# A hybrid attention and expert layer: the first prompt half joins the streams, late v groups get u's buffers, first projection weights and dilated scores are reordered

## The chip, the cores and the metric

The kernel runs on one core of a Trainium2 chip. The metric is the device time of one execution in microseconds. TensorE (PE, with PEld for its weight loads) does the matrix products and the transposes, VectorE (DVE) and ScalarE (ACT) the elementwise work, GpSimd (POOL) mostly issues gathers, and SyncE (SP) issues the other transfers.

## The reference

It is one inference step of a decoder layer in float32, for a prompt of 1024 rows and 32 sample rows (8 sequences of 4) with the same weights. Cut to what matters here:

```python
proj = rmsnorm(x, g_attn) @ w_in                   # q, kv latent, dilated qkv, memory q, gates
# branch 0: latent attention; branch 2: cross-attention into 256 memory rows
# branch 1: dilated window attention, 3 groups of 4 heads of width 64, merged by softmax weights
merged = gates[:, :, 0] * y_mla + gates[:, :, 1] * y_dil + gates[:, :, 2] * y_mem   # y_b = o_b @ w_o_b
h = x + merged @ w_out
def peer(x, w_pq, sub_keys, u_tab, v_tab):         # per block of 128 rows, x = rmsnorm(h)
    q = (xb @ w_pq).reshape(128, 8, 2, 128)
    s = jnp.einsum('thpe,pke->thpk', q, sub_keys)
    s1, i1 = lax.top_k(s[:, :, 0], 16); s2, i2 = lax.top_k(s[:, :, 1], 16)
    best, j = lax.top_k(s1[..., None] + s2[..., None, :], 16)     # 8 x 16 = 128 experts per row
    u = u_tab[eidx]                                # 16384 x 1024 tables
    a = gelu(jnp.einsum('td,tkd->tk', xb, u)) * softmax(best)
    return jnp.einsum('tk,tkd->td', a, v_tab[eidx])
h = h + peer(rmsnorm(h), ...)                      # then a last rmsnorm
```

The updated caches are outputs too; most of their bytes are plain copies of the old rows.

## The kernel before

The program is a row of stages with a barrier after each: the memory rows' norm and projection, the norm of x (`norm_rows`, tag nx), the projection `x @ w_in` (`product_rows`, tag proj, 8 chunks of 436 columns), latents, memory attention, dilated attention (tag dil), latent attention, the merging of the dilated groups (`combine_groups`), and then, for the first 512 prompt rows only, the gates and branch products (`mix_branches`), `merged @ w_out` (tag out), the second norm (tag nh) and the expert scores (`peer_scores`, tag psc). Activations lie transposed in SBUF (features on partitions).

`product_rows` holds two weight buffers. SP loads chunk c + 2 once chunk c's products are done (`load_pairs`). Just ahead of the projection, `keep_old_rows` queues 24 cache copies from DRAM to DRAM on ACT's queue.

A turn of the dilated attention takes 128 queries of one group. Two heads lie in one tile, in its partitions 0 to 63 and 64 to 127. The scores of a tile are 8 products of width 128 with a contraction of 64: `w` is the partition half, `k` the pair of heads, `j` the earlier or the own block of keys. In the trace each product has two records, so a turn shows 16.

The last stage, `peer_experts`, is one long program. Each engine's instructions are merged from streams: a stream yields a due time before each piece of work, and `in_time` emits the pieces in the order of due times. The unit is one gather group, G = 4 gathers of 128 rows x 4 KB. A block of 128 prompt rows has SPAN = 32 u groups and as many v groups; LAST = 8 prompt blocks and one of sample rows make 264 of each. `choose(k)` on DVE picks the experts of block k from S (its scores, loaded by SP), and its last step, the gate, raises `chosen`, for which POOL's first u gathers of the block wait. POOL gathers u rows into `ub` and v rows into `vb`, two places each. The dots of u rows with x run on DVE and the weighted sum of v rows on PE (acc), which raises `v_used`. At due times from 3 on the streams also carry the mix, out, norm and scores of the second prompt half (`prompt_tail_streams`, buffers carved from `arena`), whose transposed x and branch outputs had been stored to DRAM (xT_scratch, oT_scratch); further streams carry the attention of the sample rows.

## Time and profile before

| | |
|---|---|
| runs (us) | 5547.68, 5553.17, 5517.72; median 5547.68 |
| profiled execution | 5544.38 us, span 5542.8 us, mean TensorE clock 0.757 of full |
| busy share of the span | PE 61%, weight loads 30%, DVE 45%, ACT 11%, POOL 38% |
| moved | 1529 MB, of which 1111 MB are gathers |
| first u gather issued at | 2033.98 us |
| last v group done at | 5533.3 us |

The profile describes one execution. Its engine shares are averages over stages that are bound by different things, so the stages are read one by one: the timeline gives each piece of work its start, its length and what ended the idle time before it, and the table of windows gives each stretch its busy time, TensorE clock and transfer rate.

### The profile page before, as it was taken

How to read it: one execution, taken by the hardware profiler on the slowest of the kernel's cores; microseconds unless marked ns; L12 is line 12 of the kernel's file. 1: busy time of each engine (PE TensorE's matmuls, PEld its weight loads, DVE VectorE, ACT ScalarE, POOL GpSimd, SP SyncE). 2: the span in 40 equal slices, each digit the busy share in tenths (PEclk: the TensorE clock that was granted, in tenths of full speed). 3: DMA queues.
4: the chain of work that ended last, by engine and by line, in shares of the span. 5: the costliest groups of instructions: out<-in, count | busy, mean ns of one | idle time of the engine just before them, and what ended most of it. 6: DMA issues, size and time to landing. Idle time of an engine off the chain costs nothing.

```text
span 5542.8 us, 51752 instructions
## 1 busy us (share of the span) xinstructions
PE 3407.9 (61%) x16116; PEld 1643.2 (30%) x16116; DVE 2501.3 (45%) x5969; ACT 585.8 (11%) x1534; POOL 2110.7 (38%) x2221
## 2 busy tenths in 40 slices
...
GB/s 199 259 80 57 165 141 48 66 25 24 124 64 77 111 157 329 335 413 409 381 396 381 369 384 371 366 376 379 310 411 378 405 410 416 408 405 409 398 331 269
DMA packets 648295, 1529.05 MB, mean 276 GB/s; under 512 B 71130, under 2 KB 334778, under 8 KB 645931
## 3 DMA queue, kind: packets, MB, share of 16 engines
...
q14 instruction: 120, 0.98, 0.0%
...
## 4 chain that ended last, share of the span: by engine, by line
DMA 19%; DVE 16%; PE 12%; POOL 9%; issue 6%; SPq 2%; ACT 1%; ACTq 0%; DVEq 0%; POOLq 0%
DMA peer_ub<-in_peer_u,peer_eid 11%; DVE peer_ub L2609 11%; PE peer_acc L2730 6%; POOL peer_ub L2496 5%; DMA peer_vb<-in_peer_v,peer_eidT 4%; POOL peer_vb L2510 4%; PE peer_bank L1235 2%; SPq L1543 1%; DMA scores_scratch<-peer_arena 1%; PE peer_ptu L1268 1%; DMA peer_arena<-in_cache_dil 1%; PE peer_psc L1250 1%; DVE peer_ix L2530 1%; DMA peer_arena<-in_w_out 1%; PE peer_bank L2124 1%
## 5 line engine op out<-in xcount | busy, mean ns | idle before, releaser
L2609 DVE CUSTOM_DVE_ANT_0 peer_ub<-peer_ub,peer_xp 128x1024 f32<-128x1024 f32 x1056 | 1225.9, 1217 | 661.9 <-DMA peer_ub<-in_peer_u,peer_eid 619.5
L2730 PE MATMUL peer_acc<-peer_vb,peer_Z 128*32 128x512 f32 x4224 | 829.5, 927 | 1003.0 <-DMA peer_vb<-in_peer_v,peer_eidT 998.5
L2496 POOL DMA_INDIRECT peer_ub<-in_peer_u,peer_eid x1024 | 994.5, 971 | 987.3 <-DVE peer_act_in L2609 665.8
L2510 POOL DMA_INDIRECT peer_vb<-in_peer_v,peer_eidT x1056 | 1024.6, 970 | 500.7 <-issue 294.2
L2730 PEld LDWEIGHTS peer_acc<-peer_vb,peer_Z 128*32 128x32 f32 x4224 | 149.4, 147 | 1517.6 <-DMA peer_vb<-in_peer_v,peer_eidT 1143.4
L267 PE MATMUL proj_acc<-proj_w,xT 128*128 128x436 f32 x1152 | 427.5, 534 | 98.1 <-DMA proj_w<-in_w_in 96.0
L1235 PE MATMUL peer_bank<-ident,peer_arena 128*128 128x128 f32 x1024 | 215.2, 318 | 214.2 <-DVE peer_arena L1420 164.8
L2514 POOL MEMSET peer_Z<- 128x4096 f32 x1 | 3.5, 3511 | 831.8 <-POOLq L88 831.8
L267 PEld LDWEIGHTS proj_acc<-proj_w,xT 128*128 128x128 f32 x1152 | 220.5, 192 | 304.7 <-issue 300.5
L487 POOL TENSOR_TENSOR lat_ytmp<-lat_y,lat_ytab 128x192 f32<-128x192 f32 x36 | 21.2, 590 | 690.7 <-DMA lat_ytab<-in_rope_dil 688.5
L286 DVE COPY proj_o<-proj_acc 128x436 f32<-128x436 f32 x72 | 44.0, 612 | 482.3 <-PE proj_acc L267 482.3
L1347 ACT COPY peer_arena<-peer_bank 128x256 f32<-128x256 f32 x384 | 134.5, 374 | 903.2 <-PE peer_bank L1232 502.8
L1235 PEld LDWEIGHTS peer_bank<-ident,peer_arena 128*128 128x128 f32 x1024 | 123.6, 156 | 340.7 <-DVE peer_arena L1420 174.8
L2078 PE MATMUL peer_bank<-peer_arena 128*128 128x512 f32 x384 | 182.7, 632 | 50.8 <-DMA peer_arena<-in_w_o_mla 28.2
L1420 DVE COPY peer_arena<-peer_bank 128x256 f32<-128x256 f32 x192 | 81.2, 423 | 290.1 <-PE peer_bank L1235 289.7
L2252 PE MATMUL mix_pg<-xT,mix_wg 128*128 128x512 f32 x384 | 170.8, 598 | 28.4 <-DMA mix_wo<-in_w_o_mem 24.1
L2124 PE MATMUL peer_bank<-peer_arena 128*128 128x512 f32 x256 | 124.5, 643 | 8.7 <-DMA peer_arena<-in_w_peer_q 8.7
L2273 DVE TENSOR_TENSOR mix_pr<-mix_sg,mix_py 128x512 f32<-128x512 f32 x24 | 16.5, 688 | 237.9 <-ACT mix_sg L2265 237.9
L2078 PEld LDWEIGHTS peer_bank<-peer_arena 128*128 128x128 f32 x384 | 77.1, 204 | 153.0 <-issue 153.0
L2634 DVE TENSOR_TENSOR peer_h<-peer_acc,peer_h 128x512 f32<-128x512 f32 x18 | 11.6, 684 | 241.1 <-PE peer_acc L2730 241.1
L2321 PE MATMUL psc_pq<-xT,psc_w 128*128 128x512 f32 x256 | 114.0, 599 | 1.9 <-DMA psc_w<-in_w_peer_q 1.9
L1247 PE MATMUL peer_psc<-peer_arena 128*128 128x256 f32 x128 | 56.6, 532 | 95.0 <-DVE peer_arena L1420 48.8
...
## 6 DMA issues: line engine op xcount, KB each, us to landing
peer_arena<-in_cache_mla ACTq DMA_DIRECT2D x256, 144.0 KB
peer_arena<-in_cache_mla SPq DMA_DIRECT2D x256, 144.0 KB
...
peer_arena<-in_cache_dil SPq DMA_DIRECT2D x144, 128.0 KB, 17.8
peer_vb<-in_peer_v,peer_eidT POOLq DMA_INDIRECT x1056
peer_ub<-in_peer_u,peer_eid POOLq DMA_INDIRECT x1024
...
```

The costliest lines, as they stand in the source:

```text
L267: mm = pe.matmul(acc[n % 2][:, 0:chunk], xT[:, k, t * P:(t + 1) * P], wt[u][:, k, :], start=(k == 0), stop=(k == KD - 1))
L1235: mm = pe.transpose(bank[b][:, at], kv[q % KB][:, bb, g, k * P:(k + 1) * P], r.ident)
L1347: act.copy(dst, bank[b][:, 0:W]).then_inc(copied[b], 1)
L1420: dve.tensor_copy(kT[(i - 1) // 2][:, (i - 1) % 2, :], bank[b][:, 0:W]).then_inc(copied[b], 1)
L2078: mm = pe.matmul(pg[m % 2][:, :], wg[u][:, k, :], xT[:, k, :], start=(k == 0), stop=(k == KD - 1))
L2124: mm = pe.matmul(pg[c % 2][:, :], wq[c % 3][:, k, :], x2T[:, k, :], start=(k == 0), stop=(k == KD - 1))
L2252: pe.matmul(pg[m % 2][:, 0:TH], wg[u][:, k, n % 3, :], xT[:, k, rows], start=(k == 0), stop=(k == KD - 1))
L2321: mm = pe.matmul(pq[c][:, 0:TH], w[u][:, k, :], xT[:, k, c * TH:(c + 1) * TH], start=(k == 0), stop=(k == KD - 1))
L2496: pool.indirect_dma_start(ub[n % RING_U][e][:, :], None, a.peer_u, bass.IndirectOffsetOnAxis(ap=at, axis=0)).then_inc(u_loaded[n % RING_U] ...
L2510: pool.indirect_dma_start(vb[n % RING_V][e][:, :], None, a.peer_v, bass.IndirectOffsetOnAxis(ap=eidT[t % 2][:, token:token + 1], axis=0)). ...
L2609: ins = dve.tensor_tensor_reduce(out=ub[n % RING_U][e][:, :], in0=ub[n % RING_U][e][:, :], in1=xp[:, :], scale=1.0, scalar=0.0, op0=ALU.mu ...
L2730: mm = pe.matmul(acc[c][e * NS:(e + 1) * NS, :], Z[:, e, j, :], vb[n % RING_V][e][:, c * 512:(c + 1) * 512], start=(j == 0), stop=(j == V_ ...
```

## The change

It has four parts. First, `mix_branches`, the products with w_out, the second norm and `peer_scores` of the first prompt half go. `prompt_tail_streams` now runs two passes over the same buffers: pass 0 is the first half, with due times from -100 on, before the experts of block 0; pass 1 is the second half as before. In pass 0 the scores are made for the first block of 128 rows alone (16 items), then for the other three (16 items), so that `choose(0)` can run beside the latter; w_peer_q is loaded twice. The transposed x and the memory branch's outputs of both halves are stored ahead of the dilated attention, the other two branches after the merge, and pass 0 loads them back. Second, from group 236 on the v groups take turns in four places, vb and ub. Third, the first chunk of w_in is loaded ahead of the norm. Fourth, the dilated scores alternate the partition halves. Cut to its core:

```diff
-def product_rows(nc, tag, xT, w, n_cols, chunk, n_tiles, dst, add=None):
+def product_rows(nc, tag, xT, w, n_cols, chunk, n_tiles, dst, add=None, begun=None):
...
                 load_pairs(sp, pairs, s.product_ready, n_tiles, lambda u, c: sp.dma_start(
-                    wt[u][:, :, :], wv[:, :, ds(c * chunk, chunk)]).then_inc(w_loaded[u], 16))
+                    wt[u][:, :, :], wv[:, :, ds(c * chunk, chunk)]).then_inc(w_loaded[u], 16), begun is not None)
...
-                    for w in range(2):
-                        at = slice(w * E, (w + 1) * E)
-                        for k in range(2):
-                            for j, keys in enumerate((kT[(u + 1) % 2], kT[u % 2])):
+                    for k in range(2):
+                        for j, keys in enumerate((kT[(u + 1) % 2], kT[u % 2])):
+                            for w in range(2):
+                                at = slice(w * E, (w + 1) * E)
                                 c = (2 * k + j) * P
                                 mm = pe.matmul(sc[w][:, c:c + P], qT[at, k, :], keys[at, k, :], start=True, stop=True)
-                        mm.then_inc(s.scores_ready, 1)
+                                if k and j:
+                                    mm.then_inc(s.scores_ready, 1)
...
-def prompt_tail_streams(nc, a, r, sb, banks, sems, start, per):
+def prompt_tail_streams(nc, a, r, sb, banks, sems, starts, per):
...
+    PASSES = 2
...
+    items = [(0, c, 0, 1, starts[1] + per * 0.5 * c) for c in range(2 * HP)]
+    items += [(0, c, 1, NB, starts[2] + per * 0.9 * c) for c in range(2 * HP)]
+    items += [(1, c, 0, NB, starts[3] + per * (1.35 * N + 2 + 2.4 * NB + 3 + 1.0 * c)) for c in range(2 * HP)]
+    FIRST = 2 * HP
+    step = lambda i: 0.5 if i < FIRST else 0.9 if i < 2 * FIRST else 1.0
+    start_of = lambda z: starts[3] if z else starts[0]
...
+    def store(sp, i):
+        z, c, t0, t1, _ = items[i]
+        sp.wait_ge(s.scores_copied, i + 1)
+        rows = a.scores[z * TB + t0 * P:z * TB + t1 * P, c, :]
+        sp.dma_start(rows.rearrange("(t p) n -> p t n", p=P), sc[i % 2][:, 0:t1 - t0, :]).then_inc(scores_stored[i % 2], 16)
...
+        for z in range(PASSES):
+            yield start_of(z) - 3 * per
+            if z:
+                for sem in scores_stored:
+                    sp.wait_ge(sem, 8 * 2 * FIRST)
+                sp.wait_ge(s.h_stored, 16 * NB)
+                sp.wait_ge(s.xn_stored, 16 * NB)
+            sp.dma_start(xT, a.xT_h[z]).then_inc(s.loaded, 16)
+            sp.dma_start(oT, a.oT_h[z]).then_inc(s.loaded, 16)
...
+            free = o_at(z, NB - 1) + 2.25 * per
+            mine = of_pass(z)
+            for group in [mine[n:n + 2 * HP] for n in range(0, len(mine), 2 * HP)]:
+                for i in group:
+                    c = items[i][1]
+                    yield max(items[i][4] - 1.9 * step(i) * per, free)
+                    if i - mine[0] >= 3:
+                        sp.wait_ge(s.q_ready, i - 2)
+                    sp.dma_start(wq[i % 3], wqv[:, :, c * QH:(c + 1) * QH]).then_inc(wq_loaded[i % 3], 16)
+                    if i - group[0] >= 4:
+                        store(sp, i - 4)
+                free = items[group[-1]][4] + 1.5 * step(group[-1]) * per
+                yield free
+                for i in group[-4:]:
+                    store(sp, i)
...
+            for t in range(NB):
+                T_ = z * NB + t
+                yield o_at(z, t)
+                if t == 0:
+                    pe.wait_ge(s.wout_loaded, 32 * (z + 1))
+                    pe.wait_ge(s.added, 2 * KD * (z + 1))
+                for c in range(2):
+                    yield o_at(z, t) + 0.6 * c * per
+                    if t:
+                        pe.wait_ge(s.h_ready, 2 * T_ + c - 1)
+                    for k in range(KD):
+                        mm = pe.matmul(pg[c][:, :], mT[:, k, t * P:(t + 1) * P], wo_out[:, c, k, :], start=(k == 0), stop=(k == KD - 1))
+                    mm.then_inc(s.out_ready, 1)
+                    if t and c == 0:
+                        turn(t - 1)
+            yield o_at(z, NB - 1) + 2.2 * per
+            turn(NB - 1)
+            yield o_at(z, NB - 1) + 2.32 * per
+            pe.wait_ge(s.keys_loaded, 16 * (z + 1))
...
+            def queries():
+                for i in mine:
+                    _, c, t0, t1, at = items[i]
+                    yield at
+                    pe.wait_ge(wq_loaded[i % 3], 16 * (i // 3 + 1))
+                    if i == mine[0]:
+                        pe.wait_ge(s.lo_copied, NB * (z + 1))
+                        pe.wait_ge(s.hi_copied, NB * (z + 1))
+                        pe.wait_ge(s.keysT_ready, z + 1)
+                    if i >= 2:
+                        pe.wait_ge(s.qT_ready, i - 1)
+                    for k in range(KD):
+                        mm = pe.matmul(pg[i % 2][:, 0:(t1 - t0) * P], wq[i % 3][:, k, :], x2T[:, k, t0 * P:t1 * P], start=(k == 0), stop=(k == KD - 1))
+                    mm.then_inc(s.q_ready, 1)
+
+            def scores():
+                for i in mine:
+                    _, c, t0, t1, at = items[i]
+                    yield at + 1.1 * step(i) * per
+                    pe.wait_ge(s.qT_ready, i + 1)
+                    if i >= 2:
+                        pe.wait_ge(s.scores_copied, i - 1)
+                    for t in range(t1 - t0):
+                        mm = pe.matmul(py[i % 2][:, t * NK:(t + 1) * NK], qT[i % 2][:, t * P:(t + 1) * P], keysT[:, c % 2, :], start=True, stop=True)
+                    mm.then_inc(s.scores_ready, 1)
...
+    ready = {t: tuple((sem, 8 * n * FIRST) for sem in scores_stored) for t, n in ((0, 1), (1, 2), (NB, 3))}
...
+        half, half_h, half_xn, half_scores = prompt_tail_streams(nc, a, r, carved(arena), (*banks[0], *banks[1:]), prefixed("half_"),
+                                                                 (-100 * UNIT, -41 * UNIT, -31 * UNIT, 3 * UNIT), UNIT)
...
+        v_late = sems("v_late0 v_late1", 0)
+
+
+        LATE = (LAST - 1) * SPAN + 12
+        v_places = [(vb[u], v_loaded[u]) for u in range(RING_V)] + [(ub[u], v_late[u]) for u in range(RING_U)]
+        v_place = lambda n: n % RING_V if n < LATE else (n - LATE) % len(v_places)
+        v_uses = lambda n: sum(v_place(k) == v_place(n) for k in range(n + 1))
...
-                        yield (k - 2) * SPAN + 30
+                        yield (k - 2) * SPAN + 30 if k else -SPAN - 0.3
                         sp.wait_ge(s.chosen, k + CREDIT)
-                        if k == LAST // 2:
-                            for sem, value in half_done:
-                                sp.wait_ge(sem, value)
+                        for sem, value in half_scores.get(k, ()):
+                            sp.wait_ge(sem, value)
...
+                            if LATE + RING_V <= n < LATE + RING_V + RING_U:
+                                pool.wait_ge(own.dotted, LAST * SPAN + U_TURNS(LAST))
+                            elif n >= LATE + RING_V:
+                                pool.wait_ge(own.v_used, n - len(v_places) + 1)
+                            elif n >= RING_V:
                                 pool.wait_ge(own.v_used, n - RING_V + 1)
+                            rows, loaded = v_places[v_place(n)]
...
-                    at = (k - 1) * SPAN
+                    at, pace = (k - 1) * SPAN, 1 if k else 0.5
...
+            with ExitStack() as early:
+                w_in = [early.enter_context(nc.sbuf_tensor(f"w_in{u}", [P, KD, PROJ // 8], F32)) for u in range(2)]
+                w_in_loaded = [nc.alloc_semaphore(f"w_in_loaded{u}") for u in range(2)]
+                for sem in w_in_loaded:
+                    nc.gpsimd.sem_inc(sem, CREDIT)
+                nc.sync.dma_start(w_in[0][:, :, :], a.w_in.rearrange("(k p) n -> p k n", p=P)[:, :, 0:PROJ // 8]).then_inc(w_in_loaded[0], 16)
+                norm_rows(nc, "nx", a.x, a.g_attn, NT, r.ident, xT)
+                n_old = keep_old_rows(nc, a, old_rows_stored)
+                product_rows(nc, "proj", xT, a.w_in[:, 0:PROJ], PROJ, PROJ // 8, NT, a.proj, begun=(w_in, w_in_loaded))
+            nc.clear_and_free_semaphores(w_in_loaded)
+            nc.all_engine_barrier()
...
+                for z in range(2):
+                    half = slice(z * SEQ // 2, (z + 1) * SEQ // 2)
+                    nc.sync.dma_start(a.xT_h[z], xT[:, :, half]).then_inc(half_stored, 16)
+                    nc.sync.dma_start(a.oT_h[z][:, 6:10, :], r.oT_mem[:, :, half]).then_inc(half_stored, 16)
                 dilated_attention(nc, a, r)
                 latent_attention(nc, a, r)
                 combine_groups(nc, a, r)
-            nc.sync.dma_start(a.xT_b, xT[:, :, SEQ // 2:SEQ]).then_inc(half_stored, 16)
-            for src, k0, kk in ((r.oT_mla, 0, 4), (r.oT_dil, 4, 2), (r.oT_mem, 6, 4)):
-                nc.sync.dma_start(a.oT_b[:, k0:k0 + kk, :], src[:, :, SEQ // 2:SEQ]).then_inc(half_stored, 16)
-            mT = own("mT", [P, KD, SEQ // 2])
-            mix_branches(nc, a, r, xT, mT)
-            nc.sync.wait_ge(half_stored, 64)
-            product_rows(nc, "out", mT, a.w_out, D, 512, NTP // 2, a.h[0:SEQ // 2, :], add=a.x[0:SEQ // 2, :])
-        with nc.sbuf_tensor("xT2", [P, KD, SEQ // 2], F32) as xT:
-            norm_rows(nc, "nh", a.h, a.g_ffn, NTP // 2, r.ident, xT, a.xn2)
-            peer_scores(nc, a, r, xT)
+            for z in range(2):
+                for src, k0, kk in ((r.oT_mla, 0, 4), (r.oT_dil, 4, 2)):
+                    nc.sync.dma_start(a.oT_h[z][:, k0:k0 + kk, :], src[:, :, z * SEQ // 2:(z + 1) * SEQ // 2]).then_inc(half_stored, 16)
+            nc.sync.wait_ge(half_stored, 128)
+            nc.all_engine_barrier()
```

SP between the memory rows' product (pmem_w) and the first loads of the norm of x, before:

```order
L239 DMA pmem_w<-in_w_mem_kv 128x8x512 x2
L236 UNCONDITIONAL_BRANCH
L138 UNCONDITIONAL_BRANCH
L141 DMA nx_x<-in_x 128x1024
L143 DMA nx_g<-in_g_attn 128x1024
L141 DMA nx_x<-in_x 128x1024 x2
```

and now:

```order
L240 DMA pmem_w<-in_w_mem_kv 128x8x512 x2
L237 UNCONDITIONAL_BRANCH
L2789 DMA w_in<-in_w_in 128x8x436
L138 UNCONDITIONAL_BRANCH
L141 DMA nx_x<-in_x 128x1024
L143 DMA nx_g<-in_g_attn 128x1024
L141 DMA nx_x<-in_x 128x1024 x2
```

The first chunk of w_in now stands ahead of the loads of x. Behind the norm, where SP issued chunks 0 and 1 (tile proj_w), it now issues chunk 1.

SP at the first load of peer_S (peer_arena are the streams' buffers, peer_S the scores that `choose` reads, scores_scratch the stored scores), before:

```order
L2424 DMA peer_iota<-in_iota 128x16
L2424 DMA peer_g<-in_g_final 128x1024
L2432 DMA peer_S<-scores_scratch 128x2048
L2446 DMA peer_x<-xn_scratch 128x1024
L2432 DMA peer_S<-scores_scratch 128x2048
L2021 DMA peer_arena<-xT_scratch 128x4096
L2022 DMA peer_arena<-oT_scratch 128x5120
L2029 DMA peer_arena<-in_w_in 128x8x128
```

and now:

```order
L2083 DMA peer_arena<-in_w_peer_q 128x8x128
L2035 DMA scores_scratch<-peer_arena 128x128 x5
L2083 DMA peer_arena<-in_w_peer_q 128x8x128
L2353 DMA peer_S<-scores_scratch 128x2048
L2083 DMA peer_arena<-in_w_peer_q 128x8x128 x3
L2366 DMA peer_x<-xn_scratch 128x1024
L2083 DMA peer_arena<-in_w_peer_q 128x8x128
L2035 DMA scores_scratch<-peer_arena 128x3x128
```

Before, all scores are stored by other stages, and the load of peer_S opens the program. Now it stands behind the stores of block 0's last five items, with the weights of the other blocks' items on both sides.

DVE at the end of `choose(0)` (L2266 are the copies of the other blocks' scores, peer_gate raises `chosen`), before:

```order
L2563 TENSOR_TENSOR peer_S<-peer_partf,peer_iota 128x2048
L2565 TENSOR_TENSOR peer_S<-peer_S,peer_ixf 128x2048
L2566 TENSOR_REDUCE peer_num<-peer_S 128x128
L2563 TENSOR_TENSOR peer_S<-peer_partf,peer_iota 128x2048
L2565 TENSOR_TENSOR peer_S<-peer_S,peer_ixf 128x2048
L2566 TENSOR_REDUCE peer_num<-peer_S 128x128
L2570 SCALAR_TENSOR_TENSOR peer_ef<-peer_num 128x128
L2572 CAST peer_eid<-peer_ef 128x128
L2574 TENSOR_REDUCE peer_sm<-peer_ex 128x8
L2576 RECIPROCAL peer_sm<-peer_sm 128x8
L2578 TENSOR_TENSOR peer_gate<-peer_ex,peer_sm 128x128
```

and now:

```order
L2266 COPY peer_arena<-peer_psc 128x384
L2487 TENSOR_TENSOR peer_S<-peer_partf,peer_iota 128x2048
L2489 TENSOR_TENSOR peer_S<-peer_S,peer_ixf 128x2048
L2490 TENSOR_REDUCE peer_num<-peer_S 128x128
L2266 COPY peer_arena<-peer_ptu 128x384
L2494 SCALAR_TENSOR_TENSOR peer_ef<-peer_num 128x128
L2496 CAST peer_eid<-peer_ef 128x128
L2498 TENSOR_REDUCE peer_sm<-peer_ex 128x8
L2500 RECIPROCAL peer_sm<-peer_sm 128x8
L2502 TENSOR_TENSOR peer_gate<-peer_ex,peer_sm 128x128
L2266 COPY peer_arena<-peer_psc 128x384
L2266 COPY peer_arena<-peer_ptu 128x384
```

The same steps now share the queue with the sixteen copies of the other blocks' scores: the piece begins with the thirteenth, and the gate stands behind the fourteenth.

## Rows read from the trace of the kernel before

**Rows 1.** Windows: stretch, length, busy us (instructions) by engine, clock, DMA share, GB/s.

```profile
100.00:134.00 34.00, 0.00 (x0) 0.00 (x0) 0.00 (x0) 0.00 (x0) 0.00 (x0) 0.50 1.05 347
250.00:300.00 50.00, 49.29 (x136) 25.38 (x135) 5.51 (x9) 0.00 (x0) 0.00 (x0) 1.00 0.02 4
890.00:1141.00 251.00, 227.36 (x1056) 203.52 (x1056) 117.38 (x192) 61.27 (x216) 24.91 (x48) 0.50 0.21 61
1482.00:1727.00 245.00, 236.19 (x544) 103.67 (x544) 27.59 (x40) 19.46 (x28) 0.00 (x0) 0.99 0.25 63
1823.00:1969.00 146.00, 130.79 (x386) 62.56 (x386) 11.49 (x17) 9.36 (x16) 0.00 (x0) 0.98 0.29 85
1972.00:2034.00 62.00, 0.24 (x1) 0.18 (x1) 52.82 (x219) 1.59 (x2) 3.53 (x2) 0.50 0.10 34
4900.00:5293.00 393.00, 133.35 (x594) 22.35 (x594) 229.42 (x516) 7.16 (x10) 289.85 (x301) 0.62 1.02 406
5293.00:5533.00 240.00, 107.01 (x545) 18.91 (x545) 9.88 (x22) 3.08 (x6) 120.95 (x129) 0.68 0.84 299
```

**Rows 2.** Timeline at the projection: start, length, engine, line, names, [idle before <- ender].

```profile
92.42 98.66 SPq L239 DMA_DIRECT2D proj_w<-in_w_in  x3
134.62 55.91 PE L267 MATMUL proj_acc<-proj_w,xT 128*128 128x436 f32 x144 [43.58 <-DMA proj_w<-in_w_in]
```

**Rows 3.** Timeline, PE in the second and third chunk of the projection.

```profile
242.94 54.66 PE L267 MATMUL proj_acc<-proj_w,xT 128*128 128x436 f32 x144 [52.41 <-DMA proj_w<-in_w_in]
298.31 2.10 PE L267 MATMUL proj_acc<-proj_w,xT 128*128 128x436 f32 x5 [0.71 <-DVE proj_o L286]
```

**Rows 4.** Timeline, first product of the dilated attention.

```profile
889.90 0.66 PE L700 MATMUL dil_pq<-ident,dil_qk 128*128 128x128 f32 x2 [8.15 <-DMA dil_qk<-dil_scratch]
```

**Rows 5.** Timeline, one turn of the dilated attention.

```profile
958.04 1.06 PE L728 MATMUL dil_pt<-ident,dil_p 128*128 128x128 f32 x4
...
960.93 3.09 PE L715 MATMUL dil_sc<-dil_kT,dil_qT 64*128 64x128 f32 x16
...
963.04 0.69 DVE L772 SCALAR_TENSOR_TENSOR dil_sm<-dil_sc,dil_mask 128x512 f32<-128x512 f32 x1 [1.31 <-PE dil_sc L715]
...
963.96 3.67 PE L738 MATMUL dil_po<-dil_v,dil_pT 128*128 128x64 f32 x16
```

**Rows 6.** Timeline, from the merge into mix_branches.

```profile
1459.28 0.63 SPq L2874 DMA_DIRECT2D xT_scratch<-xT  x1
...
1482.12 8.78 PE L2252 MATMUL mix_pg<-xT,mix_wg 128*128 128x512 f32 x16 [24.15 <-DMA mix_wo<-in_w_o_mem]
```

**Rows 7.** Timeline, products with w_out.

```profile
1736.89 57.46 PE L267 MATMUL out_acc<-out_w,mT 128*128 128x512 f32 x128 [14.36 <-DMA out_w<-in_w_out]
```

**Rows 8.** Timeline, the product of one item of the first half's scores.

```profile
1854.98 7.03 PE L2321 MATMUL psc_pq<-xT,psc_w 128*128 128x512 f32 x16
```

**Rows 9.** Timeline, choice of block 0, the first gather and the first dot.

```profile
1973.27 0.42 SPq L2432 DMA_DIRECT2D peer_S<-scores_scratch  x1
...
1979.98 3.19 DVE L2528 MAX8 peer_m<-peer_S 128x8 f32<-128x128 f32 x16
...
2033.98 1.01 POOL L2496 DMA_INDIRECT peer_ub<-in_peer_u,peer_eid  x1 [57.29 <-DVE peer_gate L2578]
...
2055.48 1.22 DVE L2609 CUSTOM_DVE_ANT_0 peer_ub<-peer_ub,peer_xp 128x1024 f32<-128x1024 f32 x1 [13.64 <-DMA peer_ub<-in_peer_u,peer_eid]
```

**Rows 10.** Timeline, v groups of the last block.

```profile
5336.29 0.94 POOL L2510 DMA_INDIRECT peer_vb<-in_peer_v,peer_eidT  x1 [3.87 <-PE peer_acc L2730]
5337.53 0.93 POOL L2510 DMA_INDIRECT peer_vb<-in_peer_v,peer_eidT  x1 [0.30 <-issue]
...
5346.06 3.54 PE L2730 MATMUL peer_acc<-peer_vb,peer_Z 128*32 128x512 f32 x16 [6.48 <-DMA peer_vb<-in_peer_v,peer_eidT]
...
5359.73 1.08 PE L2730 MATMUL peer_acc<-peer_vb,peer_Z 128*32 128x512 f32 x4 [6.60 <-DMA peer_vb<-in_peer_v,peer_eidT]
```

**Rows 11.** Timeline, the last v group.

```profile
5529.70 3.64 PE L2730 MATMUL peer_acc<-peer_vb,peer_Z 128*32 128x512 f32 x16 [6.43 <-DMA peer_vb<-in_peer_v,peer_eidT]
```

526 lines of the change are left out of this document (180 added, 346 removed).

## The prediction

> **What bounds the kernel now.** I read the windows first [rows 1]. From the first gather (2034) to 5293 the DMA engines are full: share 1.02, 406 GB/s in the stretch shown. No part of the change takes bytes out of that stretch, so it can only begin earlier. The gain must come from ahead of the first gather and from behind 5293, where the share falls to 0.84 and 299 GB/s with no engine busy more than half of the time. Ahead of 2034 the stages follow one another, and four places show a wait or a serial step that the change touches. The projection's first two chunks wait for weights, 43.58 and 52.41 us [rows 2, 3], while the transfers run at 347 GB/s, most of it old cache rows that ACT's queue holds at the same time; by 250 these are through, 4 GB/s are left [rows 1]. The dilated attention (251 us, PE busy 227) is bound by PE at half clock, 0.50. The gates of the first half wait 24.15 us for their weights [rows 6]. And for 62 us, 1972 to 2034, only DVE works: it chooses block 0's experts, and POOL's first gather waits 57.29 us for the gate [rows 9].
>
> **The parts, against the profiled execution** (5544.38 us, 3 below the median of 5547.68; span 5542.8).
>
> *First weights.* Before, chunk 0 started at 134.62 and chunk 1 at 242.94, though both were issued at 92; chunk 2 followed without a wait at 298.31 [rows 2, 3]. Now chunk 0 lies in SBUF when the norm ends. Its 1.79 MB stand ahead of the loads of x on SP: 5 us at 347 GB/s, which I add to the norm whole. So chunk 0 runs from 98 to about 153 (54.66 us a chunk). Chunk 1, issued at 98 as the first on its queue, takes 42 us as chunk 0 did (92.42 to 134.62): it lands at 140, in time. Chunk 2 is issued when chunk 0 is done, and like chunk 1 before, it shares with the old rows until they are through. The bytes between the norm and that point are the same, so it moves with the norm, 250 to 255. Chunk 2 starts there instead of at 298.31: -43, -45 if it lands a little ahead. I take **-45**; bounds -56 (a whole chunk, no norm delay) and -25 (chunk 1 is starved again). One more barrier: **+1**.
>
> *Row halves.* One turn's 16 records last 3.09 us; the first partition half is done before 963.04, 2.1 us after its start, the whole when the next product starts at 963.96 [rows 5]. Four records of full height end 1.06 us after they start, so at this clock one follows another in 0.21 us (a record lasts 0.43). Eight of one half in a row need 8 x 0.21 + 0.43 = 2.1: agreed. The second half adds 0.9 only, instead of 1.7, so the halves already overlap in part. If they overlap throughout, all 16 take 2.1, and 0.96 x 24 turns are saved. DVE, which took up the first half at 963.04, loses nothing by that, and ACT's softmax hides behind the same PE work as before. **-23**; bounds -25 and +2 (no more overlap, and the first half ready later). The Trainium skill (TensorE: Matmul & The Clock Gate, Part 3) has matmuls start and end strictly in program order, while those of different row groups run at once. By that the halves would hardly have overlapped before, alternating would save 8 x 0.21 a turn, 41 us, and the sum would be 18 lower; the 0.9 us of rows 5 speak against it.
>
> *Stores ahead of the dilated attention.* Both halves of x and of the memory branch, 6.3 MB, stand on SP ahead of the first dil_qk load, for which PE already waits 8.15 us [rows 4]. At 347 to 406 GB/s they take 15.5 to 18 us; some 4 us of it lie in the start of the stage. **+12**, bounds 8 and 17.
>
> *First half in streams.* Before, from the first store (1459.28) to the first gate product 22.8 us [rows 6]. Now 3.1 MB of stores must land (8 us, and 2 for the wait), a barrier (2), then x and the branches come back, 4.7 MB (12), and the first weights (4, estimates from 347 to 406 GB/s): 1490, **8** later. The 24 products are the same, 128 wide as before, with the same double buffers, and cost the same (PE busy 236 of 245); the w_out load still follows the last of them. Without the change of stage the products with w_out start at 1742 instead of 1736.89 [rows 7]. They last 57.46, and three sets of eight transposes now stand between them, 2.2 us each: 1806. The norm, transposes and keys of the last tile alone: 10 (between 1794.4 and 1823 four tiles were done, 28.6): 1816. An item of block 0 is a quarter of the former (7.03 / 4 and its score, [rows 8]), 1.76 + 0.3 and some wait, 2.5 us: 16 are done at 1856. Store, load of S (6.7 us from issue to the first MAX8, [rows 9]): 1866. SP holds at this load until all 16 stores have landed, and the weights from the second three-tile item on are queued behind it; the first such item, 6.2 us on PE, covers that. From here `choose(0)` needs 54 us of DVE (1979.98 to 2033.98) and 14 copies of scores of 0.5: 1927. But its gate stands behind the fourteenth copy, and the items of three tiles cost three quarters of the 8.2 busy us of a former one (130.79 / 16, [rows 1]), 6.2: 1856 + 14 x 6.2 and the lag of the copy, 1955. The later of the two counts: the gate is at about **1957 instead of 2034, -77**. Behind it SP's second load of S waits for all 32 stores; the first MAX8 of block 1 waits for that on DVE, with the first dots queued behind it. The last items end at 1967; store, load and MAX8 put the dots at 1980, while 2055.48 - 77 = 1978.5 [rows 9]. I add 7 for that and for the transposes on PE behind the last items. Together **-70** (the +8 is inside), bounds -95 (half of the items' waits go) and -35 (an item's waits double, choose follows instead of running beside).
>
> *Late v groups.* In the tail POOL issues two groups, then waits for PE [rows 10]: a pair every 13.67 us (5346.06 to 5359.73). A place is free only once its group has landed and been used, so latency, not rate, sets the pace. From group 238 on four places leave latency out. Then a group costs what POOL needs, 4 x 1.24 = 4.96, or what the DMA needs, 2.1 MB at 406 GB/s = 5.17. Group 237 is issued at 5336 as before; 26 more at 5.17 put the last issue at 5471, and with 5 of issue, 6 of landing and 3.7 of PE the end is 5485 instead of 5533.3 [rows 11]. **-48**, bounds -55 and -30. By the Trainium skill (DMA: Bandwidth & Descriptors, Specifications) a core gets 358 GB/s of its memory; that would make 5.9 us a group and the term -30. The 406 GB/s [rows 1] hold for the same gathers, so the trace disagrees.
>
> *At nothing:* the 16 extra loads of w_peer_q, 0.5 MB per item beside 6.2 us (85 GB/s moved there before); extra waits in pass 1, as DMA sets the pace there.
>
> **Sum:** -45 + 1 - 23 + 12 - 70 - 48 = -173: 5544.4 - 173 = 5371, against the median some 3 more. I forecast **5372**.
>
> **Rivals.**
> 1. *Pass 0 at half clock, slower.* The stretch 1482 to 1969 ran at 0.98 to 0.99 in long products without pauses; in streams the items of block 0 are short and wait for ACT and DVE at every step. Where PE has such gaps the clock is 0.50 (the dilated stage). If only the small items fall, it costs 16 x 1.8 = 29; if the products fell too, 236 + 57 + 85 us would double: +378 - 178 of the other terms, about 5745. It decides from 175 us of doubling on. Against: the products keep their length and their double buffers. Chance 0.03.
> 2. *The first weights bring nothing* because chunk 1 is starved from 98 on as it was from 92: the wait only moves, and the norm is 5 later: 5420. For: at 92 two loads were queued and the second one starved. Against: a first load of 42 us. Chance 0.12.
> 3. *The tail stays latency-bound:* with more gathers in flight each lands later, at 299 GB/s still: -10 instead of -48, 5410. Against: 406 GB/s with the same gathers. Chance 0.1.
> 4. *`choose(0)` hides badly:* DVE stalls on copies that wait for PE, each step late, gate at 1990 instead of 1957: 5405. Chance 0.15.
> 5. *Halves gain nothing:* 5395. Chance 0.18, within the range in any case.
>
> **How the numbers follow.** The forecast and its near neighbours have 0.37, the rivals as given; two of them at once (0.05) give some 5450. The lower bound takes all far ends together, -11 in the weights, -25 in pass 0, -7 in the tail, -2 in the halves: 5327, and some 10 for the runs' own spread, 5315. The upper takes rival 2 or 3 with half of rival 4: 5440. A measurement of this kernel tells about 1%, 55 us, from no change; 173 is three times that. Faster by over 1%: 0.95; within 1%: 0.03; slower: 0.02 (rival 1 but for its milder half).
>
> **What would show it.** Chunk 1 of the projection starts without a wait near 153 and chunk 2 waits until 250 to 255. A dilated turn's scores last 2.1 us and turns follow every 9.3 us instead of 10.2. The first gate product comes some 30 us behind the merge, at a clock near 1. The gate of block 0 comes 75 us earlier, relative to the merge, and the copies of scores lie between DVE's steps. In the last 28 v groups POOL issues every 1.24 us without waiting for PE, and PE takes up a group every 5.0 to 5.2 us. I am wrong if a clock of 0.50 stands behind the merge, if the first dots wait long for S of block 1, or if the gathers' stretch itself gets longer.

## The result: 267 us gained, 97 us below the forecast time

| kernel | runs | median us | lowest to highest | ratio to before, 95% interval |
|---|---|---|---|---|
| before | 4 | 5542.04 | 5517.72 to 5553.17 | |
| changed | 4 | 5274.84 | 5266.49 to 5276.93 | 0.9511 [0.949, 0.9532] |

The change was forecast to save 173 us of the profiled execution, to a median of 5372 (range 5315 to 5440). The median is 5274.84, and 267 us are saved. The profiled execution of the changed kernel took 5276.93 us, span 5275.3, mean clock 0.779.

The windows of the changed kernel, by the same columns as [rows 1]:

```profile
100.00:134.00 34.00, 34.00 (x92) 17.60 (x91) 3.06 (x5) 0.00 (x0) 0.00 (x0) 0.97 1.01 349
205.00:247.00 42.00, 1.07 (x3) 0.19 (x2) 0.61 (x1) 0.00 (x0) 0.00 (x0) 0.57 0.98 340
850.00:865.00 15.00, 7.42 (x42) 5.73 (x44) 4.80 (x8) 2.81 (x10) 0.00 (x0) 0.50 0.72 167
865.00:880.00 15.00, 13.06 (x118) 11.26 (x116) 11.45 (x20) 5.61 (x21) 2.35 (x4) 0.95 0.32 89
880.00:1000.00 120.00, 95.74 (x882) 80.31 (x880) 94.81 (x163) 50.13 (x186) 20.85 (x40) 1.00 0.37 103
1360.00:1600.00 240.00, 229.45 (x535) 101.27 (x533) 27.59 (x40) 14.33 (x24) 0.00 (x0) 0.99 0.30 80
1718.00:1815.00 97.00, 96.36 (x353) 60.81 (x353) 60.81 (x236) 9.26 (x18) 2.92 (x3) 0.97 0.44 129
4680.00:5073.00 393.00, 133.85 (x594) 22.37 (x594) 229.84 (x518) 7.15 (x10) 289.56 (x302) 0.58 1.02 406
5073.00:5266.00 193.00, 96.01 (x545) 17.42 (x545) 9.71 (x22) 3.08 (x6) 120.77 (x129) 0.75 0.96 373
```

The row to look at is the fifth. The dilated attention ran at 0.50 throughout [rows 1]; now its first two turns do, and from about 867 us on the clock is 1.00, that is, TensorE runs at 2.4 GHz instead of 1.2. Nothing in the forecast had that. The gathers' stretch (the eighth row) is as before, 406 GB/s, and the tail (the last row) now moves 373 GB/s instead of 299.

Where the 267 us came from, by the same points of work in both traces. The merge's last copy, before and now, on DVE:

```profile
1458.12 0.42 DVE L860 COPY oT_dil<-comb_pd 128x256 f32 x1 [0.89 <-PE comb_pd L874]
```

```profile
1325.94 0.42 DVE L862 COPY oT_dil<-comb_pd 128x256 f32 x1 [0.89 <-PE comb_pd L876]
```

Two points that no line here shows are read from the same timelines: the projection's end (its last store issued) at 617.8 and 569.4, and the last dot of the sample rows at 5304.5 and 5084.3.

| stretch | before | after | saved | forecast |
|---|---|---|---|---|
| to the end of the projection | 617.8 | 569.4 | 48 | 44 |
| from there to the first product of the dilated attention | 272.1 | 285.0 | -13 | -12 |
| from there to the merge's last copy | 568.6 | 472.0 | **97** | **23** |
| from there to the first dot | 597.0 | 506.4 | 91 | 70 |
| from there to the last dot | 3249.0 | 3251.5 | -2.5 | 0 |
| from there to the last v group's end | 228.8 | 181.6 | 47 | 48 |

Four of the six lines are within 5 us of the forecast. One is off by 74 us, one by 21. The dilated attention alone, from its first product to the end of its last, took 249.2 us and now takes 151.6, so it holds all of the 97.

The timeline of PE at the projection, changed kernel (columns as in [rows 2]):

```profile
98.36 107.71 PE L268 MATMUL proj_acc<-w_in,xT 128*128 128x436 f32 x288 [1.88 <-POOLq L97]
247.77 52.56 PE L268 MATMUL proj_acc<-w_in,xT 128*128 128x436 f32 x137 [41.70 <-DMA w_in<-in_w_in]
```

Chunks 0 and 1 run without a wait; chunk 2 waits 41.70 us, until the old rows are through, and starts 50.5 us ahead of its start in [rows 3]. The forecast said 250 to 255.

The timeline at the start of the dilated attention, changed kernel:

```profile
854.41 0.66 PE L701 MATMUL dil_pq<-ident,dil_qk 128*128 128x128 f32 x2 [22.23 <-DMA dil_qk<-dil_scratch]
...
863.95 2.08 PE L716 MATMUL dil_sc<-dil_kT,dil_qT 64*128 64x128 f32 x16
...
870.75 1.16 PE L716 MATMUL dil_sc<-dil_kT,dil_qT 64*128 64x128 f32 x16
...
871.95 0.69 DVE L774 SCALAR_TENSOR_TENSOR dil_sm<-dil_sc,dil_mask 128x512 f32<-128x512 f32 x1 [0.39 <-PE dil_sc L716]
...
876.64 1.16 PE L716 MATMUL dil_sc<-dil_kT,dil_qT 64*128 64x128 f32 x16
```

At half clock the 16 alternating records take 2.08 us, as forecast (2.1). But from the third turn on they take 1.16, and turns follow every 5.89 us instead of 10.2. The wait of 22.23 us in the first row was 8.15 before [rows 4]: the stores of x and of the memory branch now stand ahead on SP.

The timeline from the merge to the first dot: the first store and the first gate product, then PE in three steps (the products with w_out, the items of block 0, the items of three tiles), then DVE and POOL:

```profile
1327.10 0.38 SPq L2814 DMA_DIRECT2D oT_scratch<-oT_mla  x1
...
1353.40 9.44 PE L2105 MATMUL peer_bank<-peer_arena 128*128 128x512 f32 x16 [27.61 <-DMA peer_arena<-in_w_o_mla]
```

```profile
1602.58 23.19 PE L2133 MATMUL peer_bank<-peer_arena 128*128 128x512 f32 x48 [13.14 <-DMA peer_arena<-in_w_out]
...
1666.64 1.12 PE L2119 MATMUL peer_psc<-ident,peer_arena 128*128 128x128 f32 x4 [3.91 <-DVE peer_arena L2253]
...
1673.27 6.54 PE L2159 MATMUL peer_bank<-peer_arena 128*128 128x128 f32 x32 [0.78 <-DMA peer_arena<-in_w_peer_q]
```

```profile
1712.85 0.49 PE L2170 MATMUL peer_ptu<-peer_arena 128*128 128x128 f32 x2
1718.18 13.13 PE L2159 MATMUL peer_bank<-peer_arena 128*128 128x384 f32 x32 [4.84 <-DMA peer_arena<-in_w_peer_q]
1731.15 0.83 PE L2170 MATMUL peer_psc<-peer_arena 128*128 128x128 f32 x6
1731.82 5.33 PE L2159 MATMUL peer_bank<-peer_arena 128*128 128x384 f32 x16
1736.98 0.83 PE L2170 MATMUL peer_ptu<-peer_arena 128*128 128x128 f32 x6
```

```profile
1810.90 0.29 DVE L2502 TENSOR_TENSOR peer_gate<-peer_ex,peer_sm 128x128 f32<-128x128 f32 x1
...
1811.47 1.01 POOL L2415 DMA_INDIRECT peer_ub<-in_peer_u,peer_eid  x1 [470.07 <-DVE peer_gate L2502]
...
1829.73 2.98 DVE L2452 MAX8 peer_m<-peer_S 128x8 f32<-128x128 f32 x15
1832.75 1.22 DVE L2533 CUSTOM_DVE_ANT_0 peer_ub<-peer_ub,peer_xp 128x1024 f32<-128x1024 f32 x1
```

Counted from the first store, as the forecast was (1459.28 there, 1327.10 here), the steps come out at: first gate product 26.3 us later (forecast 30.7), products with w_out 275.5 (282.7), block 0's items 346.2 (356.7) and done at 386 (396.7), gate 483.8 (497.7), first dot 505.7 (526.2, the 7 us added by hand among them). Block 0's items took the 40 us of the forecast; the three-tile items 5.83 each instead of 6.2. Every step but block 0's items is a few us better, and they add up.

The tail's timeline, PE and POOL, changed kernel:

```profile
5244.85 0.94 POOL L2434 DMA_INDIRECT peer_ub<-in_peer_v,peer_eidT  x1 [0.31 <-issue]
5246.09 0.93 POOL L2434 DMA_INDIRECT peer_ub<-in_peer_v,peer_eidT  x1 [0.30 <-issue]
5247.33 0.94 POOL L2434 DMA_INDIRECT peer_ub<-in_peer_v,peer_eidT  x1 [0.30 <-issue]
...
5253.78 3.64 PE L2655 MATMUL peer_acc<-peer_vb,peer_Z 128*32 128x512 f32 x16 [2.06 <-DMA peer_vb<-in_peer_v,peer_eidT]
5258.90 3.64 PE L2655 MATMUL peer_acc<-peer_ub,peer_Z 128*32 128x512 f32 x16 [1.48 <-DMA peer_ub<-in_peer_v,peer_eidT]
5263.95 1.92 PE L2655 MATMUL peer_acc<-peer_ub,peer_Z 128*32 128x512 f32 x16 [1.41 <-DMA peer_ub<-in_peer_v,peer_eidT]
```

POOL issues every 1.24 us and PE takes up a group every 5.1 us (5253.78, 5258.90, 5263.95), where a pair took 13.67 [rows 10].

### The profile page after: what moved, and what is told of

Same layout as the page of the kernel before. It is cut to its first block, busy times and chain, and to the rows that moved or that the text cites. A ratio compares the mean times of both kernels' runs of the same rounds, so it can differ in the third digit from the quotient of the medians.

```text
span 5275.3 us, 51934 instructions
## 1 busy us (share of the span) xinstructions
PE 3295.0 (62%) x16372; PEld 1574.0 (30%) x16372; DVE 2496.8 (47%) x5985; ACT 582.4 (11%) x1547; POOL 2106.5 (40%) x2221
## 4 chain that ended last, share of the span: by engine, by line
PE 20%; DMA 18%; DVE 16%; POOL 10%; issue 6%; SPq 3%; ACT 1%; ACTq 0%; DVEq 0%; POOLq 0%
DVE peer_ub L2533 11%; DMA peer_ub<-in_peer_u,peer_eid 10%; PE peer_acc L2655 6%; POOL peer_ub L2415 5%; POOL peer_vb L2434 4%; PE peer_bank L2105 3%; DMA peer_vb<-in_peer_v,peer_eidT 3%; PE peer_bank L2159 3%; PE peer_bank L1237 2%; PE peer_bank L2133 2%; SPq L1545 1%; DMA peer_arena<-in_w_peer_q 1%; PE peer_ptu L1270 1%; DMA peer_arena<-in_cache_dil 1%; DMA peer_arena<-in_w_out 1%
## 5 line engine op out<-in xcount | busy, mean ns | idle before, releaser
L2655 PE MATMUL peer_acc<-peer_vb,peer_Z 128*32 128x512 f32 x4000 | 782.3, 924 | 915.6 <-DMA peer_vb<-in_peer_v,peer_eidT 911.1
L2434 POOL DMA_INDIRECT peer_vb<-in_peer_v,peer_eidT x1000 | 969.3, 969 | 429.7 <-issue 278.2
L268 PE MATMUL proj_acc<-w_in,xT 128*128 128x436 f32 x1152 | 426.7, 533 | 45.0 <-DMA w_in<-in_w_in 41.7
L2105 PE MATMUL peer_bank<-peer_arena 128*128 128x512 f32 x768 | 353.2, 614 | 76.5 <-issue 29.5
L268 PEld LDWEIGHTS proj_acc<-w_in,xT 128*128 128x128 f32 x1152 | 220.2, 192 | 251.3 <-issue 246.2
L488 POOL TENSOR_TENSOR lat_ytmp<-lat_y,lat_ytab 128x192 f32<-128x192 f32 x36 | 21.3, 592 | 642.5 <-DMA lat_ytab<-in_rope_dil 640.4
L2159 PE MATMUL peer_bank<-peer_arena 128*128 128x128 f32 (+2 forms) x768 | 245.8, 476 | 17.9 <-DMA peer_arena<-in_w_peer_q 17.9
L2105 PEld LDWEIGHTS peer_bank<-peer_arena 128*128 128x128 f32 x768 | 150.6, 198 | 271.7 <-issue 271.6
L2159 PEld LDWEIGHTS peer_bank<-peer_arena 128*128 128x128 f32 x768 | 132.1, 202 | 124.8 <-issue 73.2
L2133 PE MATMUL peer_bank<-peer_arena 128*128 128x512 f32 x256 | 118.6, 621 | 21.0 <-DMA peer_arena<-in_w_out 21.0
L1252 PE MATMUL peer_psc<-peer_arena 128*32 128x256 f32 x1024 | 87.5, 470 | 0.0
```

The source lines that it names most:

```text
L268: mm = pe.matmul(acc[n % 2][:, 0:chunk], xT[:, k, t * P:(t + 1) * P], wt[u][:, k, :], start=(k == 0), stop=(k == KD - 1))
L1252: mm = pe.matmul(psc[bb * QR:(bb + 1) * QR, 0:W], qlat[:, k, rd * RB + bb, :, :].rearrange("p h t -> p (h t)"), kT[bb][:, k, :], start=Fal ...
L2105: mm = pe.matmul(pg[M % 2][:, :], wg[M % RW][:, k, :], xT[:, k, :], start=(k == 0), stop=(k == KD - 1))
L2133: mm = pe.matmul(pg[c][:, :], mT[:, k, t * P:(t + 1) * P], wo_out[:, c, k, :], start=(k == 0), stop=(k == KD - 1))
L2159: mm = pe.matmul(pg[i % 2][:, 0:(t1 - t0) * P], wq[i % 3][:, k, :], x2T[:, k, t0 * P:t1 * P], start=(k == 0), stop=(k == KD - 1))
L2434: pool.indirect_dma_start(rows[e][:, :], None, a.peer_v, bass.IndirectOffsetOnAxis(ap=eidT[t % 2][:, token:token + 1], axis=0)).then_inc(l ...
```

## Experiments

### Does the alternation lift the clock?

Theory A: the order of the row halves alone lifts TensorE's granted clock. Theory B, the rival: the clock comes from another part, such as the stores or the longer wait ahead of the stage. Two kernels tell them apart, one with the new order alone, one with all but the new order. The edit, cut to the loops (the line that raises `scores_ready` moves with them), in one direction for the first and in the other for the second:

```diff
-                    for w in range(2):
-                        at = slice(w * E, (w + 1) * E)
-                        for k in range(2):
-                            for j, keys in enumerate((kT[(u + 1) % 2], kT[u % 2])):
+                    for k in range(2):
+                        for j, keys in enumerate((kT[(u + 1) % 2], kT[u % 2])):
+                            for w in range(2):
```

The alternation alone. Expected:

> The kernel before with the alternating row halves alone. Theory A, the alternation itself lifts TensorE's granted clock in the dilated attention: clock 0.50 for the first turns, then near 1.00, a turn of 5.9 us instead of 10.2, the stage some 95 to 105 us shorter, total about 5440 to 5450 against 5542. Theory B, the lifted clock comes from another part of the change (the stores or the longer idle time ahead of the stage): clock stays at 0.50, a turn of 9.3 us, total about 5520.

Measured: 5447.14 us (5443.09 to 5465.75) against 5548.45, ratio 0.9823 [0.9789, 0.9857]; 101 us between the medians. Its windows in the dilated attention:

```profile
905.00:920.00 15.00, 13.43 (x75) 11.75 (x74) 7.13 (x12) 3.73 (x14) 2.36 (x4) 0.50 0.32 90
920.00:940.00 20.00, 17.20 (x119) 14.79 (x118) 13.59 (x23) 7.45 (x27) 2.71 (x6) 0.75 0.25 73
940.00:1045.00 105.00, 84.53 (x784) 71.27 (x783) 82.95 (x142) 42.65 (x158) 18.21 (x35) 1.00 0.37 104
```

The clock rises in the fifth turn of the stage, later than in the changed kernel, and then stays. Until then turns follow every 9.22 us (899.82, 909.04, 918.26 by the starts of their scores): the forecast's 9.3 for a turn that alternates at half clock.

All but the alternation. Expected:

> The changed kernel with the dilated scores in their old order (one partition half, then the other). Theory A: clock back at 0.50 in the dilated attention, turn 10.2 us, total about 5275 + 97 = 5370, which is what was forecast for the whole change less the 23 us of the halves. Theory B: clock stays near 1.00, turn below 7 us, total at most 5300.

Measured: 5377.18 us (5373.17 to 5381.5), ratio 0.9699 [0.9665, 0.9733], 102 us more than the changed kernel. The window of the stage:

```profile
900.00:1090.00 190.00, 174.48 (x815) 156.63 (x816) 90.34 (x148) 46.44 (x163) 19.81 (x38) 0.50 0.21 61
```

Theory A holds both ways, B falls: the alternation alone lifts the clock, and without it the clock stays at 0.50 though the stores and the wait are there.

### What in the order does it?

Two readings of theory A were left. Either the time that overlap takes out of a turn brings the clock, or it is that a record of half height, alone in the array, leaves the other half idle. The first kernel alternates after two products instead of one (loops k, w, j). Expected:

> The changed kernel with the halves alternating after every two products instead of every one. If overlap in the array is what lifts the clock, and two products in a row of one half already let most of it go: clock 0.50, scores of a turn between 2.1 and 3.1 us, turn near 9.7 us, total near 5360. If any interleaving is enough: clock near 1.00, total within 10 us of 5275.

Measured: 5283.68 and 5306.2 us. Windows:

```profile
876.00:896.00 20.00, 17.77 (x91) 15.46 (x89) 10.63 (x18) 5.34 (x19) 3.14 (x6) 0.50 0.25 72
896.00:1005.00 109.00, 90.12 (x800) 76.11 (x802) 84.54 (x146) 43.99 (x162) 18.83 (x36) 0.98 0.37 105
```

Six turns run at half clock, where the alternation by ones had two in the changed kernel and five when alone; after that it is as quick. So twos lift the clock too, and the hoped-for limit was not found. Only the first of the two runs is within 10 us of the changed kernel; the second, 31 us above it, has no profile, and why it is longer is not shown.

The second makes the products full height: q is kept in two tiles, each with the other half of the partitions zero, and the halves come in a row, as before the change. The products with zeros add nothing to the sums.

```diff
-                                mm = pe.matmul(sc[w][:, c:c + P], qT[at, k, :], keys[at, k, :], start=True, stop=True)
+                                mm = pe.matmul(sc[w][:, c:c + P], qz[w][:, k, :], keys[:, k, :], start=True, stop=True)
...
-                    act.copy(qT[:, :, :], pq[:, 0:2 * P].rearrange("p (k t) -> p k t", k=2)).then_inc(s.qT_ready, 1)
+                    act.copy(qz[0][0:E, :, :], pq[0:E, 0:2 * P].rearrange("p (k t) -> p k t", k=2))
+                    act.copy(qz[1][E:P, :, :], pq[E:P, 0:2 * P].rearrange("p (k t) -> p k t", k=2)).then_inc(s.qT_ready, 1)
```

> The changed kernel with dilated scores as full-height products: q is kept twice, each copy with the other half of the partitions zero, halves in a row, so nothing overlaps but the whole array works; ACT copies q in two pieces. If products that leave half of the array idle are what holds the clock down: clock near 1.00, scores of a turn about 1.8 us, turn about 6.5 us, total near 5290. If it is the time that overlap takes out of the turn: clock 0.50, scores of a turn about 3.6 us, turn near 10.8 us, total near 5385.

Measured: 5277.9 and 5269.11 us, the same as the alternation. Its windows and the first two turns' scores on PE:

```profile
852.00:867.00 15.00, 8.17 (x46) 7.10 (x47) 5.35 (x9) 3.65 (x12) 0.00 (x0) 0.68 0.71 164
867.00:882.00 15.00, 13.33 (x116) 12.47 (x114) 12.32 (x23) 7.73 (x27) 2.36 (x4) 1.00 0.32 90
902.00:1000.00 98.00, 84.84 (x730) 80.22 (x729) 77.86 (x132) 47.62 (x163) 16.74 (x32) 1.00 0.36 103
```

```profile
858.17 3.69 PE L717 MATMUL dil_sc<-dil_kT,dil_qz 128*128 128x128 f32 x16 [0.83 <-ACT dil_qz L750]
...
865.35 2.05 PE L717 MATMUL dil_sc<-dil_kT,dil_qz 128*128 128x128 f32 x16
```

This decides between the two. The scores of the first turn take 3.69 us, longer than the 3.09 of the old order [rows 5], nothing overlaps, and yet the clock is up before the second turn, sooner than in the other profiles. So it is not the shorter turn. What differs from the old order in PE's work is that each record spans the whole height of the array; ACT's copy of q in two pieces differs too, but leaves PE a longer wait, not a shorter one (0.83 us ahead of the first scores, 0.56 in the changed kernel and before). The alternating records are of half height as well, but there the two halves work at once, in 2.08 us.

A last question: does the order only decide whether the clock rises, or also whether it stays? The old order again, with 100 products of the identity ahead of the first turn:

```diff
+                for k in range(100):
+                    pe.matmul(po[:, 0:P], r.ident, r.ident, start=True, stop=True)
                 pe.wait_ge(s.zeroed, 1 + CREDIT)
                 turn(0, 0, 0)
```

> The changed kernel with the dilated scores in their old order, and 100 full-height products of the identity on PE ahead of the first turn (they go to a PSUM bank that is overwritten later), so that the stage is entered at full clock. If the order of the halves only decides whether the clock rises, and a raised clock stays: 1.00 through the stage, total near 5290. If the order also decides whether it stays: back at 0.50 within some turns, total 5375 to 5390.

Measured: 5371.58 us (5371.2 to 5374.8). Windows:

```profile
850.00:856.00 6.00, 6.00 (x57) 6.00 (x55) 0.00 (x0) 0.00 (x0) 0.00 (x0) 1.00 1.02 234
856.00:866.00 10.00, 6.89 (x57) 5.92 (x57) 4.80 (x8) 2.81 (x10) 0.00 (x0) 0.95 0.29 85
866.00:886.00 20.00, 18.43 (x87) 16.52 (x86) 9.79 (x16) 5.12 (x18) 2.35 (x4) 0.50 0.22 60
926.00:1090.00 164.00, 150.93 (x705) 135.91 (x704) 78.28 (x128) 40.92 (x144) 16.67 (x32) 0.50 0.21 61
```

The stage is entered at full clock; in the second turn it falls back to 0.50 and stays there. So the old order does not keep a raised clock either. The first turn's wait for ACT (1.67 us) cannot be what tells the two orders apart: it is 1.73 us in the changed kernel, where the clock rises in the second turn.

### The other parts alone

Each other part on the kernel before. The late v groups:

> The kernel before with the four places for the last v groups alone. As forecast: a group every 5.1 us from group 238 on, total 48 us less than before, about 5494. Rival, the tail stays bound by the landing of gathers: 5530.

Measured: 5503.52 us (5496.65 to 5513.84) against 5549.4, ratio 0.9937 [0.9905, 0.997]; 46 us between the medians, where the forecast had 48.

The first weights:

> The kernel before with the first w_in chunk loaded ahead of the norm, alone. As forecast: chunk 1 starts without a wait, chunk 2 waits until 248 to 255 us for its weights, total 45 to 50 less, about 5495. Rival, chunk 1 is starved instead: total about 5545.

Measured: of 12 runs nine took 5491.94 to 5509.54 (median 5503.7, 46 below before) and three 5388.73 to 5416.93. The profiled one is of the nine: chunk 2 starts at 245.70 after a wait of 40.79 us, the dilated attention starts 50 us earlier than before and is at 0.50 throughout. The three are lower than the nine by 87 to 115 us, the size of what the dilated stage saves at full clock, and their mean clock is higher, 0.770 to 0.778 against 0.748 to 0.760. None of them has a profile, so that reading is not shown. (The ratio of 0.9722 [0.9674, 0.977] rests on those three alone and is not the price of this part.)

The first half in streams, with its stores:

> The kernel before with the first half's last stages in streams, alone (the stores ahead of the dilated attention included, the other three parts undone). By the trace of the changed kernel: 90 us gained between the merge and the first gather, 13 lost ahead of the dilated attention, total 75 to 80 less than before, about 5465. As forecast: 58 less, about 5485. If the clock in the dilated attention comes from this part, some 90 more: about 5390.

Measured: 5463.85 us (5459.39 to 5468.52), ratio 0.986 [0.9799, 0.9921]; 86 us between the medians. The dilated attention's first product waits 22.28 us, as in the changed kernel. The four parts alone add up to 101 + 46 + 46 + 86 = 279, 12 more than the 267 of the whole change, or 4 more if its 5274.84 is held against the 5549.4 of these runs.

### Can the two waits that are left go?

The changed kernel still waits 41.70 us for chunk 2's weights and 22.23 us at the dilated attention. First try: the old rows' copies go behind the dilated attention, and x is stored on ACT's queue ahead of the projection.

```diff
-                n_old = keep_old_rows(nc, a, old_rows_stored)
+                for z in range(2):
+                    nc.scalar.dma_start(a.xT_h[z], xT[:, :, z * SEQ // 2:(z + 1) * SEQ // 2]).then_inc(half_stored, 16)
                 product_rows(nc, "proj", xT, a.w_in[:, 0:PROJ], PROJ, PROJ // 8, NT, a.proj, begun=(w_in, w_in_loaded))
...
                 dilated_attention(nc, a, r)
+                n_old = keep_old_rows(nc, a, old_rows_stored)
                 latent_attention(nc, a, r)
```

> The changed kernel with the copies of the old cache rows queued between the dilated and the latent attention instead of ahead of the projection, and with both stores of transposed x on ACT's queue ahead of the projection instead of on SP ahead of the dilated attention. If the wait of the projection's third chunk (41.7 us) only comes from the old rows: gone, and 6 to 9 us less at the start of the dilated attention; 5 to 20 us lost in the latent attention, where ACT issues the 24 copies and the first loads share the DMA engines: total 5235 to 5250. Rival, the copies cost the latent attention as much as they cost the projection: total 5265 or more.

Measured: 5315.02 us (5304.74 to 5319.49), 40 us worse than the changed kernel. The projection ends at 525.7 instead of 569.4 and the dilated attention's first wait falls to 10.21 us; but the latent attention takes 348 us instead of 260. PE's timeline in that stage names the place:

```profile
1101.90 3.53 PE L941 MATMUL mla_pkv<-ckvT,mla_w 128*64 128x512 f32 x4 [76.14 <-DMA mla_w<-in_w_kv_up]
```

This is the third set of weights of the stage, which SP issues at 1023.58; it stands behind the same copies, some 44 MB, for 76 us. The first products wait 26.91 us, where they wait 13.44 in the changed kernel. The rival holds, and by more than it said: the copies cost the latent attention 88 us, the projection 41.70.

Second: only the stores of x and of the memory branch change queue (`nc.sync` to `nc.scalar`).

> The changed kernel with the four stores of x and of the memory branch ahead of the dilated attention on ACT's queue instead of SP's. If dil_qk only waits because it stands behind them on SP: first product of the stage 10 us earlier, total 8 to 12 less than 5275. If they share the DMA engines whatever the queue: within 4 us of 5275.

Measured: 5266.17 us (5257.78 to 5282.62). The first product starts 10 us sooner after the memory attention:

```profile
838.99 0.66 PE L701 MATMUL dil_pq<-ident,dil_qk 128*128 128x128 f32 x2 [12.44 <-DMA dil_qk<-dil_scratch]
```

That is 12.44 us of wait instead of 22.23. SP's first loads of dil_qk, in the changed kernel and here:

```profile
841.44 3.64 SPq L675 DMA_DIRECT2D dil_qk<-dil_scratch  x2
```

```profile
830.84 2.18 SPq L675 DMA_DIRECT2D dil_qk<-dil_scratch  x2
```

SP comes to them 4.3 us behind the end of the memory attention instead of 9.3, and the first product follows their issue after 8.2 us instead of 13.0. So half of the gain is SP's time to issue the stores. The stores still cost something on the other queue: before the change the first product came 3.9 us behind the issue. Both readings hold in part. The runs spread by 25 us, so the total alone doesn't tell it from the changed kernel. Third, the same with 40 products of the identity ahead of the first turn:

> The same stores on ACT's queue, and 40 full-height products of the identity on PE ahead of the first turn, while PE waits for dil_qk. If the first turns' half clock comes from PE's idle time ahead of them: the first turns take 6 us instead of 8 to 10, 5 us less than with the stores alone, total near 5260. Rival, the warming products end after the data have come and delay the first turn: no gain over the stores alone.

Measured: 5269.56 us (5267.05 to 5277.67): nothing gained. PE entered the first turn at full clock, its scores took 1.16 us, then it waited 4.58 us for the second dil_qk (3.61 without the warming) and was at 0.50 until about 871. Without the warming the clock was up at about 853.

Last, the copies in three lots, with the four stores on ACT's queue as in the second try. ACT issues each lot inside the projection, only when the weights of the chunk after next have landed:

```diff
+                for c in range(2 * pairs):
+                    act.wait_ge(s.product_copied, (c + 1) * n_tiles + CREDIT)
+                    act.dma_start(dv[:, :, c * chunk:(c + 1) * chunk], o[c % 2][:, :, :]).then_inc(stored[c % 2], 16)
+                    if c < len(beside):
+                        act.wait_ge(w_loaded[c % 2], 16 * (c // 2 + 2) + CREDIT)
+                        beside[c]()
```

> The changed kernel with the four stores on ACT's queue, and the 24 copies of old cache rows in three lots of 11 to 17 MB that ACT issues inside the projection: each only when the weights of the chunk after next have landed, so that they pass while PE works on two chunks. If the 41.7 us wait of chunk 2 is only a matter of who comes first on the DMA engines: no chunk waits more than a few us, projection over near 525 instead of 569 us, total 5275 - 42 - 9 = 5225. Rival, a lot is not through when the next weights are due and each chunk waits some 10 us: total 5255.

Measured: 5232.21 us (5218.34 to 5239.09), ratio 0.9436 [0.9421, 0.9452]: 43 us below the changed kernel, 34 below the kernel with the stores on ACT alone, and the fastest of all. PE at the projection:

```profile
96.00 107.13 PE L264 MATMUL proj_acc<-w_in,xT 128*128 128x436 f32 x288 [1.88 <-POOLq L97]
203.84 96.48 PE L264 MATMUL proj_acc<-w_in,xT 128*128 128x436 f32 x263 [0.70 <-DVE proj_o L283]
```

Chunk 2 follows with a gap of 0.70 us, and the projection ends at 523.2 instead of 569.4: the 41.70 us were the copies' doing.

## Why the prediction was wrong

The step that failed is the term for the row halves: "-23; bounds -25 and +2". It measures 97 us in the traces and 101 to 102 between medians, with the alternation alone and with it alone undone. What the step said of one turn at half clock came out: 2.1 us for 16 records, 2.08 measured; turns every 9.3 us, 9.22 measured. The working behind the 2.1 was partly luck, though: eight records in a row have seven steps of 0.21 us between them, so its "8 x 0.21 + 0.43 = 2.1" is 1.9. What the step took for granted is the clock. It read 0.50 in [rows 1] as given for the stage and worked out the saving "at this clock". The clock hung on the order that the change replaces: with full-height or interleaved records it is 1.00. So the saving is not that of the scores from 3.09 us to 2.08; whole turns went from 10.2 us to 5.89, all but the first two of 24.

The forecast put the clock among its rivals, but on one side only: pass 0 might lose it. It explained the dilated stage's 0.50 by gaps on PE. The same row spoke against that: PE was busy 227.36 of 251 us there, 91%, and the longest wait in a steady turn is 0.9 us. A stage as busy as that at half clock needs another reason, and its scores, with 64 rows of the array at work where the projection's products have 128, were there to be asked. The Trainium skill (TensorE: Matmul & The Clock Gate, Part 1) also ties the clock to how busy PE has been; busy time as the profile counts it does not bear that out here, since the full-height variant is at 1.00 with PE busy 84.84 of 98 us and the old order at 0.50 with 174.48 of 190.

The forecast also named a larger saving for the step, 41 us, if the halves hardly overlapped before. The Trainium skill (TensorE: Matmul & The Clock Gate, Part 3) has matmuls of different row groups run at once but start and end strictly in order. The 2.08 us show the first; whether records end in order no run here shows. The full-height halves in a row, 3.69 us, are what no overlap takes; the old order took 3.09, so it overlapped by 0.60 us, and the forecast was right to read that from [rows 5].

The first half in streams was right in mechanism and too small in size: 91 us from the merge to the first dot instead of 70. The way from the merge to the first gate product took 26.3 us instead of 30.7 (the forecast's own terms, 8, 2, 2, 12 and 4, add up to 28, not to the 30.7 of its 1490), the transposes between the w_out products 2.7 us in all instead of 6.6 (60.2 us with them instead of 57.5), a three-tile item 5.83 instead of 6.2. The 7 us added for the dots' second wait didn't come: first gather to first dot is 21.3 us, and 21.5 before [rows 9]. The gate did stand behind the fourteenth copy, paced by PE's items, as forecast.

The other terms held. First weights: 48 against 45 less 1, and chunk 2 is the one that waits. Stores ahead of the dilated attention: 13 against 12. Late v groups: 47 against 48, at 5.1 us a group; the 5.9 that the forecast set beside its own 5.17 did not come. Of the rivals none came true. Without the row halves the kernel takes 5377 us, where the forecast without its 23 us would have been 5395; the 18 us between them are about the 21 of the streams.
